# A hybrid attention and pooling layer on eight cores: merge products in pieces behind the score steps, transfers queued where their places come free, prompt value products on halves, first FFN tiles reordered

**Trace summary.** How to read it: one execution, slowest core, us unless ns; L and a number is a source line. 1 busy time by engine, 2 the same in 40 slices (tenths; PEclk the granted TensorE clock), 3 DMA queues, 4 the chain that set the end, 5 groups by cost and what they waited for, 6 DMA issues and landing times.

```text
span 890.1 us, 14165 instructions; the slowest of 8 cores (875.3 to 890.1 us)
## 1 busy us (share of the span) xinstructions
PE 757.4 (85%) x4676; PEld 411.0 (46%) x4676; DVE 477.5 (54%) x716; ACT 375.7 (42%) x660; POOL 247.8 (28%) x244
## 2 busy tenths in 40 slices
PE   0277599996678987789997997999999999999997
PEld 0233254543423443244475744556665555544443
DVE  3045363458554562356463456988888888611111
ACT  4045364785353443242352354456555565400000
POOL 2034200321200111010633271364444434422232
PEclk9999799997788999899999997999999999999999
DMA  9989922287892865553946784394333332433111
GB/s 179 153 178 179 249 95 34 42 81 98 106 177 48 112 83 78 90 73 127 245 62 95 98 110 77 48 131 61 48 48 48 48 49 36 60 83 83 48 71 71
DMA packets 92953, 84.64 MB, mean 95 GB/s; under 512 B 7378, under 2 KB 84050, under 8 KB 92884
## 3 DMA queue, kind: packets, MB, share of 16 engines
q0 software_dynamic: 76064, 55.65, 46.3%
q1 hardware_dynamic: 16820, 28.10, 10.8%
HBM read 128.89 MB, written 10.49 MB: 157 GB/s over the span
## 4 chain that ended last, share of the span: by engine, by line
PE 66%; DMA 13%; ACT 6%; issue 6%; DVE 3%; SPq 3%; POOL 2%; ACTq 0%; POOLq 0%; DVEq 0%
PE ps L791 16%; PE ps L811 12%; PE ps L795 9%; PE ps L703 5%; DMA sb_EB<-eb 5%; DMA sb_ring<-w_mod 4%; PE ps L727 3%; PE ps L715 3%; PE ps L753 2%; PE ps L580 2%; SPq L1316 2%; PE ps L591 2%; DMA sb_ring<-w_np 2%; PE ps L569 1%; DMA sb_xin<-xs 1%
## 5 line engine op out<-in xcount | busy, mean ns | idle before, releaser
L1002 DVE SCALAR_TENSOR_TENSOR sb_tab<-ps,sb_cvec,sb_tab 128x510 f32<-128x510 f32 (+1 forms) x264 | 196.8, 749 | 34.5 <-ACT sb_tab L986 16.0
L791 PE MATMUL ps<-sb_hT_p,sb_ring 128*128 128x512 bf16 x704 | 155.5, 379 | 0.0
L986 ACT ACTIVATE sb_tab<-ps,sb_cvec 128x512 f32<-128x512 f32 x132 | 102.3, 777 | 97.9 <-PE ps L791 61.7
L456 POOL TENSOR_TENSOR sb_actT<-sb_tab 128x512 bf16<-128x512 f32 x66 | 84.0, 1272 | 143.0 <-ACT sb_tab L970 143.0
L811 PE MATMUL ps<-sb_ring,sb_actT 128*128 128x512 bf16 x528 | 114.1, 379 | 0.0
L791 PEld LDWEIGHTS ps<-sb_hT_p,sb_ring 128*128 128x128 bf16 x704 | 68.7, 98 | 79.1 <-issue 0.4
L795 PE MATMUL ps<-sb_hT_s,sb_ring 128*128 128x258 bf16 x704 | 82.5, 276 | 1.5 <-DVE sb_hT_s L999 1.5
L811 PEld LDWEIGHTS ps<-sb_ring,sb_actT 128*128 128x128 bf16 x528 | 51.7, 98 | 62.1
L795 PEld LDWEIGHTS ps<-sb_hT_s,sb_ring 128*128 128x128 bf16 x704 | 69.1, 98 | 15.9 <-issue 1.7
L912 ACT ACTIVATE sb_PT<-ps 128x514 bf16<-128x514 f32 (+1 forms) x72 | 44.2, 614 | 57.4 <-PE ps L665 56.5
L994 DVE TENSOR_TENSOR sb_ybuf<-ps,sb_GF 128x512 f32<-128x512 f32 x24 | 16.6, 692 | 95.6 <-PE ps L811 95.6
(11 more groups left out here) (171 smaller groups left out, 1076.6 us busy)
## 6 DMA issues: line engine op xcount, KB each, us to landing
sb_ring<-w_mod POOLq DMA_DIRECT2D x12, 1024.0 KB, 18.2
sb_ring<-w_up POOLq DMA_DIRECT2D x22, 512.0 KB, 8.2
sb_ring<-w_in POOLq DMA_DIRECT2D x18, 512.0 KB, 11.3
sb_xin<-xs SPq DMA_DIRECT2D x9, 512.0 KB, 9.1
sb_xin<-xp SPq DMA_DIRECT2D x8, 512.0 KB, 9.6
sb_xres_p<-xp SPq DMA_DIRECT2D x8, 512.0 KB, 7.8
sb_ring<-w_down POOLq DMA_DIRECT2D x4, 1024.0 KB, 8.5
yp<-sb_ybuf SPq DMA_DIRECT2D x16, 256.0 KB, 2.0
```

Of the source, the lines that this page charges most:

```text
L456: e.tensor_tensor(out=dst, in0=tab[:, s, 0, :], in1=tab[:, s, 1, :], op=ALU.mult).then_inc(*inc("act.T", k))
L791: i = e.matmul(ps[:, b, :], lhsT=r[:, kc, o0:o0 + 128], rhs=hT_p[:, kc, t * 512:(t + 1) * 512], start=kc == 0, stop=kc == 7)
L986: e.activation(out=dst, in_=src, func=AF.Identity, scale=cvc[:, ch, 1:2], bias=cvc[:, ch, 3:4]).then_inc(*inc("cv.%s0" % nm, k))
L1002: return e.scalar_tensor_tensor(out=out, in0=a, scalar=s, in1=b, op0=op0, op1=op1)
```

**Starting point.**

| | before |
|---|---|
| time, median of 3 runs (lowest to highest) | 888.16 us (887.96 to 890.18) |
| the profiled execution: time, span of its slowest core | 891.69 us, 890.1 us |
| spans of the 8 cores | 875.3 to 890.1 us |
| granted TensorE clock, mean of each core | 0.952 to 0.960 |
| PE busy (matmul) | 757.4 us, 85% |
| DVE, ACT, POOL busy | 477.5, 375.7, 247.8 us |
| PE share of the chain that ended last | 66% (DMA 13%, ACT 6%) |

**Reference program.**

```python
def _layer(x, cond, attend, ...):
    sa, ca, ga, sf, cf, gf = _modulation(cond, w_mod, b_mod)   # silu(cond) @ w_mod + b_mod
    h = _modulated_norm(x, norm_mix_g, sa, ca)                 # rms(x, g) * (1 + scale) + shift
    p, q, k, v, gp, gn = _mixer_inputs(h, w_in, q_norm_g, k_norm_g)
    na = attend(q, k, v)           # prompt: dense in 256 tokens; sample: 8x16 window + 512 cached keys, with bias
    pool = _pool_mixer(p, pool_w, pool_scale)                  # centred means, windows 2/4/8/16
    x = x + ga * _merge(pool, na, gp, gn, w_pool_proj, w_na_proj, w_o)
    h = _modulated_norm(x, norm_ffn_g, sf, cf)
    x = x + gf * _conv_ffn(h, w_up, ffn_conv_w, ffn_conv_b, w_down)
    return x, k, v                                             # y, new_k, new_v

def _merge(pool_out, na_out, gp, gn, w_pool_proj, w_na_proj, w_o):
    a = pool_out @ w_pool_proj
    b = na_out @ w_na_proj
    return (jax.nn.sigmoid(gp) * a + jax.nn.sigmoid(gn) * b) @ w_o

def _conv_ffn(h, w_up, conv_w, conv_b, w_down):
    u = h @ w_up
    up = jnp.pad(u, ((0, 0), (1, 1), (0, 0)))
    u = up[:, :-2] * conv_w[0] + up[:, 1:-1] * conv_w[1] + up[:, 2:] * conv_w[2] + conv_b
    a, g = jnp.split(u, 2, axis=-1)
    return (jax.nn.silu(a) * g) @ w_down
```

**Change tried.** The parts:

- Start: TensorE takes the first three modulation units, then transposes the first four chunks, then takes the fourth unit; the first half of the key product waits only for the first half of the transposed rows. The second group's transposes are set between value products. SyncE loads chunks 4 to 7 once the key weights are there, and chunks 8 to 11 between the stores instead of ahead of them.
- Prompt attention: the products of probabilities and values go to the upper and lower 64 partitions in turn, numerators in 256 columns and denominators in the other 256 (8 matmuls instead of 4), so that ScalarE's Ln and VectorE's multiply are one instruction of 128 partitions each instead of two of 64.
- Sample attention: each merge product is cut into pieces of two matmuls, and pieces are set behind every score step; the plan spreads 0.96 of them over the steps instead of 0.88, and the cumulative-sum chain goes 3 at a time. Ring and bias loads are queued from the plan, each at the step after which its place is free. A ring row unit is loaded earlier.
- Late stage: the output projection's chunks and the second norm's transposes change places among the sample's merge steps.
- FFN: tiles (0,0), (0,1), (1,0), (1,1) go first, with the transposes of the sample's second norm between them, then (0,2) and (1,2).

```diff
@@ -68,9 +68,9 @@
 def _kv_plan():
 
 
-    out = [("N", c) for c in range(4)] + [("T", (0, i)) for i in range(4)]
-    out += [("K", 0), ("K", 1), ("KR", 0), ("K", 2), ("KR", 1), ("K", 3), ("KR", 2), ("V", 0), ("N", 4), ("KR", 3), ("K3", 0), ("V", 1), ("N", 5),
-            ("K3", 1), ("N", 6), ("V", 2), ("K3", 2), ("N", 7), ("V", 3), ("K3", 3)] + [("T", (1, i)) for i in range(4)]
+    out = [("N", c) for c in range(4)] + [("T", (0, i)) for i in range(4)] + [("MOD", 3)]
+    out += [("K", 0), ("K", 1), ("KR", 0), ("K", 2), ("KR", 1), ("K", 3), ("N", 4), ("KR", 2), ("V", 0), ("N", 5), ("KR", 3), ("K3", 0), ("V", 1), ("N", 6), ("N", 7),
+            ("K3", 1), ("T", (1, 0)), ("V", 2), ("K3", 2), ("T", (1, 1)), ("V", 3), ("T", (1, 2)), ("K3", 3), ("T", (1, 3))]
     out += [("K", 4), ("N", 8), ("KR", 4), ("V", 4), ("K", 5), ("N", 9), ("KR", 5), ("V", 5), ("K3", 4), ("K", 6), ("N", 10), ("KR", 6), ("V", 6),
             ("K3", 5), ("T", (2, 0)), ("K", 7), ("N", 11), ("T", (2, 1)), ("KR", 7), ("V", 7), ("T", (2, 2)), ("K3", 6), ("T", (2, 3)), ("N", 12)]
     for g in (2, 3, 4):
@@ -114,7 +114,7 @@
                 out.append(("PV", done))
             done = (j, b)
             if j == 1 and b == 3 or j >= 2:
-                n = 2 if j < 3 else 1
+                n = 1 if j < 3 else 2
                 out += chain[:n]
                 chain = chain[n:]
     return out + [("PV", done)], chain
@@ -131,26 +131,38 @@
     return sum(n for _, _, _, n in TILES[t][k][2])
 
 
-COST = {"MB": 8, "MD": 8, "MA": 4, "MC": 4, "X": 3, "ROW": 8}
+COST = {"PB": 2, "PD": 2, "PA": 2, "PC": 2, "MB": 2, "MD": 2, "MA": 2, "MC": 2, "X": 3, "ROW": 8}
 
 
 def _sample_plan(chain):
 
 
-    dense = [(m, (0, t)) for t in range(2) for m in ("MB", "MD")] + [("X", g) for g in range(4)] + [(m, (0, t)) for t in range(2) for m in ("MA", "MC")]
+
+    def pieces(m, oc, t):
+        return [("P" + m, (oc, t, i)) for i in range(0, 6 if m in "BD" else 2, 2)] + [("M" + m, (oc, t))]
+
+    dense = []
+    for g, (t, m) in enumerate([(0, "B"), (0, "D"), (1, "B"), (1, "D")]):
+        dense += pieces(m, 0, t) + [("X", g)]
+    for t in range(2):
+        dense += pieces("A", 0, t) + pieces("C", 0, t)
     for oc in range(1, 8):
         if oc in (2, 3):
             dense.append(("ROW", oc - 2))
         for t in range(2):
-            dense += [("MB", (oc, t)), ("MD", (oc, t)), ("MA", (oc, t)), ("MC", (oc, t))]
+            dense += [s for m in "BDAC" for s in pieces(m, oc, t)]
+
+    loads = {("MD", (1, 1)): ("pn", "p", 1, 1), ("ROW", 0): ("g", "p", 1, 0, 4), ("ROW", 1): ("g", "p", 1, 1, 2), ("MD", (3, 1)): ("o", 0, 3),
+             ("MC", (3, 1)): ("o", 1, 0), ("MD", (5, 1)): ("g", "s", 0, 0, 4), ("MC", (7, 1)): ("pn", "s", 0, 1), ("MD", (7, 1)): ("g", "s", 0, 1, 2)}
+    loads.update({("AS", (j, t, 8)): ("eb", j + 1, t) for j in range(3) for t in range(2)})
     chain = chain + [s for g in range(4) for s in _chain_plan("s", g)]
     steps = [(j, t, k) for j in range(4) for t in range(2) for k in range(9)]
-    total = 0.88 * sum(COST[d[0]] for d in dense)
+    total = 0.96 * sum(COST[d[0]] for d in dense)
     out, spent, av = [], 0, 0
     for i, s in enumerate(steps):
         out.append(("AS", s))
-        out += chain[:2]
-        chain = chain[2:]
+        out += chain[:3]
+        chain = chain[3:]
         while dense and spent < total * (i + 1) / len(steps):
             spent += COST[dense[0][0]]
             out.append(dense.pop(0))
@@ -158,18 +170,27 @@
         while av <= i - (2 if steps[av][2] else 3):
             out.append(("AV", steps[av]))
             av += 1
-    return out + [("AV", k) for k in steps[av:]] + dense
+    out += [("AV", k) for k in steps[av:]] + dense
+    return [r for s in out for r in ((s, ("U", loads[s])) if s in loads else (s,))]
 
 
 def _late_plan():
 
 
     S = lambda oc, names: [("S" + n, oc) for n in names]
-    out = S(0, "BD") + [("WO", 0), ("WO", 1), ("NQ", 0), ("WO", 2), ("NQ", 1), ("WO", 3), ("NQ", 2), ("WO", 4), ("NQ", 3), ("WO", 5), ("T2", (0, 0)), ("T2", (0, 1)), ("NQ", 4)]
-    out += S(0, "AC") + [("T2", (0, 2)), ("NQ", 5)] + S(1, "BD") + [("U", "g10")] + S(1, "AC") + [("T2", (0, 3))] + S(2, "BDAC") + S(3, "BD") + [("U", "g11")] + S(3, "AC")
-    out += [("U", "pn1"), ("WO", 6)] + S(4, "BD") + [("NQ", 6), ("WO", 7)] + S(4, "AC") + [("NQ", 7)] + S(5, "BD") + [("U", "up0")] + S(5, "AC") + S(6, "BDAC") + S(7, "BDAC")
+    out = S(0, "BD") + [("WO", 0), ("WO", 1), ("NQ", 0), ("WO", 2), ("NQ", 1), ("WO", 3), ("NQ", 2), ("WO", 4), ("NQ", 3)]
+    out += S(0, "AC") + [("T2", (0, 0)), ("NQ", 4)] + S(1, "BD") + [("U", "g10"), ("T2", (0, 1))] + S(1, "AC") + [("T2", (0, 2))] + S(2, "BD") + [("T2", (0, 3))] + S(2, "AC")
+    out += S(3, "BD") + [("U", "g11")] + S(3, "AC") + [("U", "pn1"), ("WO", 5)] + S(4, "BD") + [("WO", 6), ("NQ", 5), ("WO", 7), ("NQ", 6)] + S(4, "AC") + [("NQ", 7)]
+    out += S(5, "BD") + [("U", "up0")] + S(5, "AC") + S(6, "BDAC") + S(7, "BDAC")
     out += [("T2", (1, i)) for i in range(4)] + [("U", "up1"), ("WO", 12), ("U", "up2"), ("WO", 8), ("NQ", 12), ("WO", 9), ("NQ", 8), ("WO", 10), ("NQ", 9), ("WO", 11), ("NQ", 10), ("NQ", 11)]
     return out
+
+
+def _ffn_plan():
+
+    out = [("F", (0, 0)), ("F", (0, 1)), ("TH", 0), ("F", (1, 0)), ("T2", (2, 0)), ("T2", (2, 1)), ("F", (1, 1)), ("T2", (2, 2)), ("T2", (2, 3)),
+           ("F", (0, 2)), ("F", (1, 2)), ("ROW", 0), ("ROW", 1)]
+    return out + [("F", (h, t)) for h in range(2, 22) for t in range(3)]
 
 
 def _write_program(known):
@@ -277,7 +298,8 @@
     kv_plan = _kv_plan()
     q_plan, chain_rest = _q_plan()
     s_plan = _sample_plan(chain_rest)
-    late_plan = _late_plan()
+    late_plan, ffn_plan = _late_plan(), _ffn_plan()
+    tiles = [k for step, k in ffn_plan if step == "F"]
     gn = lambda g: 4 if g < 2 else 3
     first = lambda g: 4 * g if g < 2 else 8 + 3 * (g - 2)
     G1, S1 = (lambda c: G1F[:, c, :]), (lambda c: modF[:, c, 0:8])
@@ -385,28 +407,18 @@
             w = sum(_step_width(t, k) for k in range(4, 9))
             e.dma_start(out=EB[:, t, :, 0:w], in_=eb_d[j, t, :, :, 0:w]).then_inc(*dma("EB%d" % t, (j, t)))
 
+        pn_unit("p", 0, 0)
         mod_unit(9, 3)
-        pn_unit("p", 0, 0)
         g_unit("p", 0, 0, 1)
         g_unit("p", 0, 1, 3)
         eb_load(0, 0)
         row_unit(0, 0, 4)
+        row_unit(0, 1, 2)
         eb_load(0, 1)
-        row_unit(0, 1, 2)
-        eb_load(1, 0)
-        pn_unit("p", 1, 1)
-        g_unit("p", 1, 0, 4)
-        eb_load(1, 1)
-        g_unit("p", 1, 1, 2)
-        eb_load(2, 0)
-        o_unit(0, 3)
-        o_unit(1, 0)
-        eb_load(2, 1)
-        eb_load(3, 0)
-        g_unit("s", 0, 0, 4)
-        eb_load(3, 1)
-        pn_unit("s", 0, 1)
-        g_unit("s", 0, 1, 2)
+        by_name = {"pn": pn_unit, "g": g_unit, "o": o_unit, "eb": eb_load}
+        for step, k in s_plan:
+            if step == "U":
+                by_name[k[0]](*k[1:])
...
-        for u in (0, 1, 2, 3):
+        for u in (0, 1, 2):
             mod_feat(u, "mod")
         for step, c in kv_plan:
-            if step == "T":
+            if step == "MOD":
+                mod_feat(c, "mod")
+            elif step == "T":
                 norm_tr(c[0], c[1], "t0" if c[0] == 0 else "tr")
             elif step == "K":
-                if c % 4 == 0:
-                    hT_ready(c // 4)
+                if c == 4:
+                    hT_ready(1)
...
+                        e.wait_ge(*at("hT.act", (0, 2 * half)))
+                        e.wait_ge(*at("hT.dve", (0, 2 * half + 1)))
...
-                for o in range(2):
+                for den in range(2):
                     for kc in range(2):
-                        p0 = o * 512 + kc * 256
-                        i = e.matmul(ps[:, b, o * 256:(o + 1) * 256], lhsT=V_p[:, 2 * b4 + kc, j, 64 * o:64 * o + 128], rhs=PT[:, n % 2, p0:p0 + 256],
-                                     start=kc == 0, stop=kc == 1, skip_group_check=True)
+                        for o in range(2):
+                            p0, v0 = o * 512 + kc * 256, 64 if den else 128 * o
+                            i = e.matmul(ps[64 * o:64 * o + 64, b, den * 256:(den + 1) * 256], lhsT=V_p[:, 2 * b4 + kc, j, v0:v0 + 64],
+                                         rhs=PT[:, n % 2, p0:p0 + 256], start=kc == 0, stop=kc == 1, skip_group_check=True)
                 i.then_inc(*inc("PV.mm", k))
...
+            elif step in ("PB", "PD", "MB", "MD"):
+                nm, (oc, t), k0 = step[1], k[0:2], k[2] if step[0] == "P" else 6
+                j, q, o0 = oc // 4, (oc // 2) % 2, (oc % 2) * 128 + (0 if nm == "B" else 256)
+                if k0 == 0:
+                    ready(("g", "p", j, q))
+                    take("main", (nm, "p", oc, t), ("M.s%s" % nm, (oc, t)))
+                r, b = R[slot[("g", "p", j, q)]], bank[(nm, "p", oc, t)]
+                for kc in (k0, k0 + 1):
```

(100 more changed lines are left out.)

**Outcome.** New time over old: 0.9731, so faster.

The kernel after takes 866.19 us (median of 4 runs, 863.21 to 866.91), against 889.17 us for the kernel before on the same chip: ratio of the mean times 0.9731, 95% interval 0.9698 to 0.9764, so 2.7% faster.

A forecast was written before the change was run, and what follows sets the result against it. Waits, not one full engine, were taken to hold the kernel where the change acts; TensorE is full from about 556 us. Terms summed to 32 us, less 8 given back: 888.2 - 24 = 864 us, range 846 to 881.

The forecast's parts named there:

- 11 from the bias loads: Sample attention: bias loads hold TensorE 12.3 us; queued right after their place is free, they give back 11 us.
- 4 from the score buffers: Sample attention: score buffers hold TensorE 6.2 us; pieces behind every score step win 4 us of these.
- 4 of clock: Sample attention: clock 0.93 over 160 us is a deficit of 11 us; closer packing returns 4 us.
- Prompt attention: Value products on halves cost nothing, since pairs run side by side; the shorter Ln and multiply give 2 us.
- Given back: Taken off the 32 us: 8 us for waits that turn into others, with DMA, vector work and buffers in the chain.
- the rival that the loads of x from SyncE's queue would hold the DMA engines whatever the order: Late stage, from a follow-up's forecast: w_np still lands over 28 us after issue, kernel 863 to 867 us; no chance given.
- Start: Of 38.4 us on modulation weights, 7 us won by moving transposes and half the key product into that wait.
- Second norm and FFN start: The 5.5 us wait for the second norm's last transposed rows and the sample's transposes ahead of the FFN: 4 us.
- The other side: Pieces delay scores and exponentials in 72 steps, 0.5 us each: 36 us against 24, ending near 900 us; slower 0.08.

**Why the prediction was right, and where its terms were off.**

The forecast was 864 us and the measured time 866.19 us. The argument was: from the FFN on TensorE is full, ahead of it waits hold it; the change takes waits away, and some of them come back elsewhere. That is what happened. By stage 34.5 us were won against 32 forecast, and 9.7 us given back against 8. But the start and the prompt attention missed by more than half, in opposite directions, and the sample attention's sum was right with wrong parts. That the total came within 3 us is in part luck.

**Main cause of the gain: waits of TensorE in the sample attention, and the clock that the longest of them cost.** The stage fell from 175.8 to 157.5 us (medians of eight cores, as all stage times here). 12.1 us of this is idle time (25.6 to 13.5) and 6.3 us is busy time at a better clock (150.5 to 144.2 us for the same products, clock 0.931 to 0.967). The forecast took 19 us here: 11 from the bias loads, 4 from the score buffers and 4 of clock.

The score buffers were worth more than forecast. Their waits fell from 11.4 to 1.3 us. With the merge products whole again and nothing else changed they were 9.1 us, and the stage was 9.0 us longer, 8.3 of it idle.

The bias waits were smaller than read, and they had a second price. They were 7.4 us, not 12.3, which is core 1's figure and the longest of the eight. On core 1, TensorE waited 4.9 us for a bias load until 338.0 us and 6.1 us until 364.2 us, and it ran at half clock right behind the first and from within the second on (columns: stretch, length, TensorE, its weight loads, VectorE, ScalarE, GpSimd, then clock, DMA share, GB/s):

```profile
338.20:341.70 3.50, 3.50 (x12) 1.28 (x11) 0.00 (x0) 0.60 (x1) 0.00 (x0) 0.51 0.00 0
362.10:369.00 6.90, 4.47 (x16) 1.41 (x17) 0.00 (x0) 1.21 (x2) 0.00 (x0) 0.51 0.61 123
```

Time at half clock is twice the missing share of the clock times the length. Over the stage it was 23.9 us before and 10.2 us after. It was 10.2 us as well with whole merge products, where no bias wait is left but the short waits for score buffers are back, and 14.1 us with the loads in the old order, where 2.1 us of bias waits are left. So the step of the forecast that closer packing returns the clock does not hold: the clock came back with the end of the long bias waits.

The new load order was not alone in ending them. With the loads in the old order the bias waits came back to 2.1 us only, and the stage grew by 4.0 us, not by 11. 9.0 and 4.0 leave 5.3 us of the 18.3, about the 5.3 us of bias waits that stayed away in both runs. Which other part of the change took them away, no run shows; the denser plan is unlikely, since spreading 0.88 of the pieces in place of 0.96 made the stage 2.0 us shorter still.

**Prompt attention: mis-sized, 2 us forecast and 10.3 us measured.** That the doubled matmuls cost nothing was right: with 128 half matmuls TensorE was busy for 70.26 us of the stage on core 1, with 64 full ones for 69.01 us, and the two of a pair start 3 to 4 ns apart. The Trainium skill says so in "TensorE: Matmul & The Clock Gate", section "Why this matters for your kernels": matmuls with few output rows run side by side when their outputs lie in different column groups; the trace agrees, by those numbers. ScalarE's Ln took 378 ns over 64 partitions and 378 ns over 128, so 16 of them replaced 32. Put back alone, the old shapes cost 3.2 us. The larger part, 7.1 us, came with the rest of the change, and the forecast had no term for it. It had sized the stage by a row of 200 to 250 us, but the stage begins at 149.3 us on core 1 and is 92.6 us long. Of the 7.1 us, 5.4 us is busy time at a better clock (74.0 us before, 68.6 us with only the old shapes put back), and the time at half clock fell from about 20 to about 10 us. On core 1, apart from 3.4 us right at the stage's start, such stretches begin 56 us into the stage in the kernel before, at 205.1 us, behind a wait of 2.1 us for VectorE; with only the old shapes put back that wait is 0.6 us and they begin 70 us into the stage. Among the edits that could have moved it are two: the stage's list sets the cumulative-sum chain's steps once, then twice, a turn instead of twice, then once, and GpSimd issues one projection load ahead of a modulation load. No run put either back alone, so the cause of these 7.1 us stays open. The waits for the chain's rows (`pT`) are not it: they fell from 8.8 us before to 5.4 us after, but were 8.1 us with the old shapes, so that fall came with the halves.

**The clock.** In the kernel before, waits of TensorE in the prompt attention (2.1 us until 203.1 us, 1.6 us until 208.7 us, 3.8 us until 220.2 us, on core 1) have stretches at half clock around or behind them:

```profile
205.00:212.00 7.00, 5.38 (x19) 2.52 (x18) 6.30 (x13) 3.06 (x7) 3.76 (x5) 0.51 0.70 93
212.00:218.00 6.00, 4.34 (x42) 2.78 (x40) 4.41 (x11) 4.89 (x11) 0.00 (x0) 1.00 1.11 146
218.00:226.00 8.00, 5.83 (x40) 3.64 (x40) 4.78 (x7) 1.65 (x4) 0.00 (x0) 0.57 1.22 158
```

0.51 is the 1.2 GHz level and 1.00 the 2.4 GHz level. The forecast took 4 us of regained clock in the sample attention, where it was 6.3 us, and left the clock out for the prompt attention, where it was 5.4 us. The Trainium skill's page "TensorE: Matmul & The Clock Gate", section "What's actually happening", names the same two levels, the lower one for an array that has idled; the trace agrees.

**Given back: 8 us forecast, 9.7 us measured, and the cause is one pair of loads.** The forecast spoke of waits that turn into others and named no place. It was the sample's merge, 80.2 to 89.9 us. The new queue issues the gate columns of the sample's chunks 2 and 3 ahead of the projections `w_pp` and `w_np`, because their place comes free a moment earlier; the projections are needed first. `w_np` landed 34.8 us after its issue. The chain of waits of core 1, after:

```profile
375.15 1.74 PE ps L718 x8
377.42 1.24 POOL sb_ring L336 x2
379.89 34.84 DMA sb_ring<-w_np
415.08 3.60 PE ps L781 x16
```

TensorE idled for 9.5 us there, and the clock fell for what followed. Busy time by stretch, core 1 after:

```profile
382.00:409.30 27.30, 22.73 (x112) 11.55 (x112) 11.39 (x15) 9.07 (x19) 13.40 (x10) 0.94 1.10 233
409.30:420.00 10.70, 4.92 (x29) 3.81 (x30) 1.80 (x3) 0.37 (x1) 0.00 (x0) 0.52 0.21 36
420.00:472.60 52.60, 48.91 (x408) 38.43 (x407) 23.07 (x34) 20.90 (x37) 14.85 (x14) 1.00 0.63 81
```

With only these two loads in the other order, the same stage of core 1 reads:

```profile
387.40:465.90 78.50, 74.53 (x548) 52.76 (x549) 36.01 (x51) 30.35 (x56) 28.77 (x25) 0.98 0.82 141
```

and the kernel took 858.45 us instead of 866.19 us, the stage 80.3 us instead of 89.9 us. That settles it against the rival that the loads of x from SyncE's queue would hold the DMA engines whatever the order. Those loads of x have a part in it, though: with 0.88 of the pieces spread, and so 9 us of lead for those loads instead of 2, the wait for `w_np` fell to 4.5 us and the stage to 83.0 us in the bad order too. It was not the new order of output projection and second norm: with the old one the stage took 93.7 us. The Trainium skill, "DMA: Bandwidth & Descriptors", section "Two DMAs through the same engine are not ordered", says that within one queue of a DMA engine descriptors start in order; the runs agree, as the 1 MB issued first was paid by the load behind it: 34.8 us from issue to landing behind the gate columns, 24.0 us ahead of them.

**Start: 7 us forecast, 3.2 us measured by the first query product, and even that is not clear of the scatter.** The wait for modulation weights fell from 38.4 to 34.0 us on core 1, and the sample's first key product began 4.3 us earlier in the median core. The six kernels of the experiments share this start. In them that product began 3 to 4 us earlier too, but the first query product came at 146.7 to 148.4 us, against 148.6 before and 145.4 after. Waits took the place of the one that shrank: on core 1, 3.6 us for the key weights and 3.6 us for the value weights, which are queued behind the modulation weights, where the kernel before had none. The step that failed was to count 7 us of work moved into a wait whose end is set by the queue of loads, with no row for when the key and value weights land.

**Second norm and FFN start: 4 us forecast, 2.7 us measured.** The wait for the last transposed rows went from 5.5 to 1.1 us; the one for the sample's rows at the FFN's start went from 1.5 to 3.1 us.

**The other side did not come.** The forecast's worst case was that pieces delay the next scores by 0.5 us in each of 72 steps. They did the opposite: waits for the score buffers fell from 11.4 to 1.3 us in the median core, and came back to 9.1 us with the products whole. The likely reason is that a piece of two matmuls behind every score step covers ScalarE's exponential (614 ns each) where 8 matmuls behind some steps left others bare.

**What to carry to other kernels.**

Work that only fills should be cut so small that every step of the bound chain has some of it behind it: the same matmuls in pieces of two instead of eight were worth 9.0 us over 72 steps here. When loads are queued as places come free, check the order in which they are used as well: the two orders differed in one pair of loads here and cost 9.6 us of one stage. Read a wait over all cores before sizing a term by it: 12.3 us on the slowest core was 7.4 us in the median. And look at the clock behind a long wait: ending the bias waits also gave back about 6 us of busy time.

**What was unexpected of the hardware.**

The price of one late load was not only its wait: TensorE idled for 9.5 us, the clock read 0.52 over the 10.7 us that hold the end of that wait and the next products, and TensorE's busy time for the stage rose from 74.53 us (right order) to 76.56 us. Short waits did not do this: with whole merge products, 14 waits of at most 0.9 us for score buffers, 8.7 us in all, left the clock of core 1's sample attention at 0.97 (0.96 in the kernel after). Loads of one size differ widely by what is issued around them: in the kernel after, the two 512 KB halves of `w_np` for the sample took 34.8 and 15.5 us from issue to landing on the same core.
